# An encoder trunk in fp32 pairs on one core: where the sums of the adaLN blocks, their loads, one set of transposes and the bias copies stand

## The chip, the core and the metric

The kernel runs on one core of a Trainium2 chip. The metric is the device time of one launch in microseconds (us), the median of three runs. Engines are named as in the profile: PE is TensorE, DVE VectorE, ACT ScalarE, POOL GpSimd, SP the engine that issues nearly all DMAs here.

## The reference

Two layers work on 512 tokens of width 1024. A vector `mod` of six blocks (1024 wide each) is made per layer from the conditioning vector `c`; it scales and shifts the input of each half of a layer and gates its output.

```python
c_act = jax.nn.silu(c)
for l in range(DEPTH):
    mod = (c_act @ w_ada[l] + b_ada[l])[:, None, :]
    sh_a, sc_a, g_a, sh_m, sc_m, g_m = jnp.split(mod, 6, axis=-1)
    h = x * (1.0 + sc_a) + sh_a
    proj = h @ w_in[l]
    a_q, a_k, a_v, b_cq, b_ckv, b_kr, c_q, c_k, c_v = jnp.split(proj, IN_SPLITS, axis=-1)
    y_a = dilated_mixture(...)   # A: 4 heads, windows, shared relative-position bias
    y_b = mla_attention(...)     # B: 4 heads, low-rank q and kv, rotary part of 32
    y_c = axial_gqa(...)         # C: 8 query heads on 2 kv heads, rms norm, 2-D rope
    y = jnp.concatenate([heads_to_seq(y_a), heads_to_seq(y_b), heads_to_seq(y_c)], -1) @ w_o[l]
    x = layer_norm(ALPHA * x + (1.0 + g_a) * y, ln1_g[l], ln1_b[l])
    h = x * (1.0 + sc_m) + sh_m
    y = jnp.square(jax.nn.relu(h @ w1[l])) @ w2[l]
    x = layer_norm(ALPHA * x + (1.0 + g_m) * y, ln2_g[l], ln2_b[l])
```

`w_ada` has 6144 columns a layer, the hidden width of the MLP is 4096, and everything is fp32.

## The kernel before

**Products.** Every fp32 operand is split into a high part of type fp32r and the rest, a low part, and a product is three matmuls (`three`, L1790 to L1792): high by high, low by high, high by low. Weights come in slabs of 128 rows by up to 512 columns into a ring of eight slots (`slab_raw`). ACT copies a slab to `slab_hi`, DVE writes the difference to `slab_lo`, and PE may then use it. When PE has used a slot (`slab_free`), SP loads the next slab into it.

**Stages of a layer.** Slabs are numbered 0 to 63 before the MLP, eight to a chunk: QA (C queries), QKV (the rest of the C queries, C keys and values), B_CQ (16 to 23), B_CKV (24 to 31), A_V (32 to 39, the value chunk), A_QK (40 to 47), and two chunks of w_o (48 to 63). Then come eight groups of the MLP of 16 slabs each (8 of w1, 8 of w2). Between A_QK and w_o stands the attention, 64 units of one head and 128 queries: heads C, then A, then B.

**C queries.** `cst` holds C's queries and keys, one tile of 128 tokens after the other. DVE puts the rotary positions and the norm on each tile (`rope_tile`, which ends in the multiply of L1268): tiles 0 and 1 after the splits 27 and 30, tiles 2 and 3 after the splits 35 and 38. POOL computes the norms' roots for it. After the value chunk PE turns the queries by 16 transposes (L1973, job `tc`). ACT copies each of the four result banks in two halves to `qC`, and DVE writes the low halves (L1306). Then PE turns C's keys and B's queries (L1982, job `tk`). The first product of A_QK takes the banks of `tc`, so that it must wait until both ACT and DVE have read them (`bank_free`); `tk` takes the banks of the value chunk, which ACT's copies to `vA` free.

**adaLN sums.** Half a block of `mod` (512 columns, here called a block) is a sum of eight pieces on DVE, `ada_sum += w_ada[k] * c[k]` (L1091), of 128 x 512 each. Its weights come in two loads of 1 MB into the two halves of `ada_w`; a half may be loaded when the sum before has used it, and SP waits for that (`ada_half`) with every later DMA of its queue behind it. A table, `ADA_LOADS`, says after which slab of layer 0 each half is loaded. In layer 0 block 0 is summed before slab 16 is split, block 1 piece by piece with the splits of B_CQ, block 2 in two parts around the low halves of `qC` and the splits of A_QK, block 3 just before the split of slab 48, blocks 4 and 5 after the attention. The gate of the MLP (two blocks) is summed in the first step of the MLP of its own layer, and layer 0's other steps sum the blocks of layer 1.

**Order.** Each engine runs its own list in the order in which the code issues it; semaphores tie the lists. Nothing is reordered, so an instruction that waits holds everything behind it on its engine.

**Bias.** The relative bias of the A heads is a row per head in DRAM (`scratch`). Sixteen DMAs spread it to 128 rows, four a head, one after each of the slabs 24 to 39; `band` loads read them after slab 55. The A heads need the first two bands at unit 32.

## Time and profile before

| what | us |
|---|---|
| median of three runs | 1343.76 (1343.13 to 1343.97) |
| the profiled execution's own time | 1341.76 |
| its span | 1340.0 |
| PE busy / DVE busy / ACT busy / POOL busy in it | 1299.1 / 972.2 / 603.3 / 317.2 |

The span is from the first to the last recorded instruction; 1.76 us lie around it. The shares of the chain that ended last are PE 77%, DVE 12%, ACT 5%, DMA 3%. PE's busy time is modelled for pipelined matmuls, so it counts a matmul that overlaps its neighbour as busy to its end: the starts in the timeline say more. One product of 128 x 512 starts 0.227 us after the one before in the MLP groups (timeline of PE), one of 128 x 256 0.12 us. The two ends of the kernel are not touched by the change; the stretches that are lie between 57 and 155, 297 and 392, 755 and 815, and 949 and 1045 us.

### The profile page before, as it was taken

Reading aid. Unit: us, or ns where it says so; the run is one execution under the profiler, and the core shown is the slowest. Engines: PE = TensorE matmul, PEld = TensorE weight load, DVE = VectorE, ACT = ScalarE, POOL = GpSimd, SP = SyncE. Lnnn points to the kernel's source line nnn. Section 1 sums busy time; section 2 is a strip of 40 time slices with the busy share of each in tenths; the row PEclk is TensorE's granted clock in tenths of the full one; section 3 lists DMA queues with packets and bytes.
Section 4 is the critical chain, followed back from the end, with each engine's and each line's share of the span. In section 5 each row is a group of like instructions: output and inputs, shape, how many; then the busy total and the mean of one; then the engine's idle time right before and its main releaser. Section 6 shows DMA issues by size and latency. Waiting matters only on the chain.

```text
span 1340.0 us, 19979 instructions
## 1 busy us (share of the span) xinstructions
PE 1299.1 (97%) x6888; PEld 1106.5 (83%) x6888; DVE 972.2 (73%) x1646; ACT 603.3 (45%) x1244; POOL 317.2 (24%) x428
## 2 busy tenths in 40 slices
PE   7998999999999999999999999999999999999996
PEld 5897797988878888888879977888897888888885
DVE  6779898867787867876674668997679456544678
ACT  4465889824323222212255668995263222221321
POOL 0041376603010110010030506774130010001005
PEclk9999999999999999999999999999999999999998
DMA  9774100142644664462224330010335333323322
GB/s 360 282 233 143 57 1 28 64 154 68 234 159 158 224 206 146 172 225 88 85 69 151 113 122 1 15 46 24 118 124 181 97 95 97 100 94 95 101 94 102
DMA packets 89217, 165.09 MB, mean 123 GB/s; under 512 B 8435, under 2 KB 19059, under 8 KB 89132
## 3 DMA queue, kind: packets, MB, share of 16 engines
q1 hardware_dynamic: 88980, 163.71, 36.7%
q8 instruction: 50, 0.82, 0.2%
q14 instruction: 35, 0.29, 0.1%
q10 hardware_dynamic: 152, 0.28, 0.1%
HBM read 161.84 MB, written 4.21 MB: 124 GB/s over the span
## 4 chain that ended last, share of the span: by engine, by line
PE 77%; DVE 12%; ACT 5%; DMA 3%; POOL 1%; issue 1%; SPq 0%; DVEq 0%; ACTq 0%
PE bank L1790 23%; PE bank L1792 22%; PE bank L1791 22%; PE bank L2070 4%; DVE ada_sum L1091 2%; DMA ada_b<-in_b_ada 1%; PE bank L2054 1%; PE bank L1729 1%; DMA slab_raw<-in_w 1%; DVE stats L1453 1%; DVE sqr L1436 1%; PE bank L2046 1%; PE bank L2045 1%; DVE ada_sum L1118 1%; DVE h_lo L1540 1%
## 5 line engine op out<-in xcount | busy, mean ns | idle before, releaser
L1790 PE MATMUL bank<-hT_hi,slab_hi 128*128 128x512 f32 (+1 forms) x640 | 236.6, 370 | 3.0 <-DVE qC L1306 3.0
L1792 PE MATMUL bank<-hT_hi,slab_lo 128*128 128x512 f32 (+1 forms) x640 | 235.4, 368 | 0.0
L1791 PE MATMUL bank<-hT_lo,slab_hi 128*128 128x512 f32 (+1 forms) x640 | 235.4, 368 | 0.0
L1532 DVE TENSOR_TENSOR slab_lo<-slab_raw,slab_hi 128x512 fp32r<-128x512 f32 x240 | 166.7, 741 | 86.8 <-ACT slab_hi L1035 64.6
L1790 PE MATMUL bank<-slab_hi,h_hi 128*128 128x512 f32 x512 | 200.5, 392 | 1.9 <-DVE slab_lo L1532 1.9
L1792 PE MATMUL bank<-slab_hi,h_lo 128*128 128x512 f32 x512 | 199.3, 389 | 0.0
L1791 PE MATMUL bank<-slab_lo,h_hi 128*128 128x512 f32 x512 | 199.2, 389 | 0.0
L1790 PE MATMUL bank<-slab_hi,hT_hi 128*128 128x384 f32 (+3 forms) x448 | 154.2, 344 | 7.9 <-DVE slab_lo L1194 4.5
L1792 PE MATMUL bank<-slab_hi,hT_lo 128*128 128x384 f32 (+3 forms) x448 | 151.5, 338 | 0.0
L1791 PE MATMUL bank<-slab_lo,hT_hi 128*128 128x384 f32 (+3 forms) x448 | 151.5, 338 | 0.0
L1790 PEld LDWEIGHTS bank<-hT_hi,slab_hi 128*128 128x128 f32 x640 | 120.6, 188 | 25.3 <-DVE qC L1306 5.6
L1792 PEld LDWEIGHTS bank<-hT_hi,slab_lo 128*128 128x128 f32 x640 | 120.6, 188 | 20.1
L1791 PEld LDWEIGHTS bank<-hT_lo,slab_hi 128*128 128x128 f32 x640 | 120.7, 189 | 19.5
L694 ACT ACTIVATE slab_hi<-slab_raw 128x512 fp32r<-128x512 f32 (+3 forms) x144 | 75.0, 548 | 104.6 <-DMA slab_raw<-in_w_o 57.6
L1194 DVE TENSOR_TENSOR slab_lo<-slab_raw,slab_hi 128x512 fp32r<-128x512 f32 (+3 forms) x128 | 71.7, 590 | 66.5 <-ACT slab_hi L694 66.4
L1790 PEld LDWEIGHTS bank<-slab_hi,h_hi 128*128 128x128 f32 x512 | 96.1, 188 | 24.2 <-issue 4.1
L1792 PEld LDWEIGHTS bank<-slab_hi,h_lo 128*128 128x128 f32 x512 | 96.1, 188 | 20.2
L1791 PEld LDWEIGHTS bank<-slab_lo,h_hi 128*128 128x128 f32 x512 | 96.1, 188 | 19.8 <-issue 0.2
L1091 DVE SCALAR_TENSOR_TENSOR ada_sum<-ada_w,c_col,ada_sum 128x512 f32<-128x512 f32 x140 | 107.1, 765 | 5.3
L1565 DVE TENSOR_TENSOR acc<-bank,acc 128x512 f32<-128x512 f32 x96 | 59.6, 682 | 63.0 <-PE bank L1792 63.0
L633 POOL TENSOR_TENSOR smax<-smax,mone 128x1 f32<-128x1 f32 x120 | 68.9, 574 | 134.1 <-ACT prob L963 133.6
L1790 PEld LDWEIGHTS bank<-slab_hi,hT_hi 128*128 128x128 f32 x448 | 85.0, 190 | 15.9 <-ACT slab_hi L694 5.0
(224 smaller groups left out, 2453.5 us busy)
## 6 DMA issues: line engine op xcount, KB each, us to landing
slab_raw<-in_w SPq DMA_DIRECT2D x256, 256.0 KB, 2.8
ada_w<-in_w_ada SPq DMA_DIRECT2D x42, 1024.0 KB, 7.3
slab_raw<-in_w_in SPq DMA_DIRECT2D x48, 192.0 KB, 4.6
slab_raw<-in_w_o SPq DMA_DIRECT2D x32, 256.0 KB, 2.7
boot_w<-in_w_ada SPq DMA_DIRECT2D x6, 1024.0 KB, 11.8
slab_raw<-in_w_in SPq DMA_DIRECT2D x16, 256.0 KB, 2.7
band<-bias_rows SPq DMA_DIRECT2D x8, 448.0 KB, 4.4
slab_raw<-in_w_in SPq DMA_DIRECT2D x16, 144.0 KB, 2.1
```

What stands on the lines that cost most here:

```text
L633: after(step(pool.tensor_tensor(smax[:, u % 4, 2:3], smax[:, u % 4, 1:2], mone[:, 0:1], ALU.pow)))
L694: act.activation(slab_hi[:, slot, 0:width], slab_raw[:, slot, 0:width], ACT.Copy).then_inc(slab_hi_done, 1)
L1091: return dve.scalar_tensor_tensor(out=dst, in0=ada_w[:, k // 4, k % 4, :], scalar=c_col[:, 1, k:k + 1], in1=ada_b[:, :] if k == 0 else dst ...
L1118: ins = dve.scalar_tensor_tensor(out=dst, in0=src, scalar=c_col[:, 1, k:k + 1], in1=dst, op0=ALU.mult, op1=ALU.add)
L1194: dve.tensor_tensor(slab_lo[:, slot, 0:width], slab_raw[:, slot, 0:width], f32(slab_hi[:, slot, 0:width]), ALU.subtract).then_inc(slab_lo_ ...
L1436: dve.tensor_tensor(sqr[:, t % 2, :], src[:, :], gate[:, n, 512 * j:512 * j + 512], ALU.mult).then_inc(evac_dve, 1)
L1532: dve.tensor_tensor(slab_lo[:, slot, :], slab_raw[:, slot, :], f32(slab_hi[:, slot, :]), ALU.subtract).then_inc(slab_lo_done, 1)
L1565: dve.tensor_tensor(dst, set_[t][:, :], dst, ALU.add).then_inc(evac_dve, 1)
L1790: pe.matmul(dst, a_hi, w_hi, start=first, stop=False)
L1791: pe.matmul(dst, a_hi, w_lo, start=False, stop=False)
L1792: return pe.matmul(dst, a_lo, w_hi, start=False, stop=last)
L2070: ins = pe.transpose(t_bank(u)[:, k * P:(k + 1) * P], prob[:, u % 4, k * P:(k + 1) * P], ident[:, :])
```

## The change

1. Layer 0: block 1's pieces stand with the splits of A_V (32 to 39) instead of those of B_CQ (16 to 23). All of block 2 stands after the split of slab 47. The loads move accordingly: after slabs 28, 31, 42, 46, 50 and 52.
2. The sixteen bias copies stand together behind slab 55, ahead of the band loads.
3. Both layers: PE turns the C queries between the sixth and the seventh slab of the value chunk. ACT copies three of the four turned banks before it copies the values, and the fourth after.
4. Both layers: the first block of the MLP's gate is summed ahead of the MLP loop: two pieces before the last low halves of `hT`, one after the second of them, five with and after the splits of w2 that precede the loop. Its two loads are issued right after the loads of `lnrow`, ahead of the first slab of w1. The first step of the loop keeps only the second block.

```diff
-ADA_LOADS = {20: [2], 21: [3], 32: [4], 36: [5], 47: [6, 7], 55: [8, 9], 56: [10], 57: [11]}
+ADA_LOADS = {28: [2], 31: [3], 42: [4], 46: [5], 50: [6], 52: [7], 55: [8, 9], 56: [10], 57: [11]}
@@ SP
-                    if l == 0 and 24 <= i < 40:
-                        h, part = divmod(i - 24, 4)
-                        if i == 24:
-                            sp.wait_ge(band_out, 16)
-                        sp.dma_start(scratch[h, 32 * part:32 * part + 32, :],
-                                     scratch[h, P:P + 1, :].broadcast_to([32, 1024])).then_inc(band_wide, 16)
@@
                     if l == 0 and i == 55:
+                        sp.wait_ge(band_out, 16)
+                        for h in range(4):
+                            for part in range(4):
+                                sp.dma_start(scratch[h, 32 * part:32 * part + 32, :],
+                                             scratch[h, P:P + 1, :].broadcast_to([32, 1024])).then_inc(band_wide, 16)
                         sp.wait_ge(band_wide, 256)
@@
+                own_at = LAST_AT if l else GATES_AT
+                for half in range(2):
+                    wait_apart(sp, ada_half, own_at * 2 + (half - 1))
+                    ada_load(l, slice(512 * 10, 512 * 11), half)
+
                 w1_slabs(0, l * SLABS + PRE + 1, 0)
@@ group_slabs
-                    for half in range(2):
+                    for half in range(0 if first else 2):
                         wait_apart(sp, ada_half, at * 2 + (half - 1))
                         ada_load(lay, cols[0], half)
@@ ACT
-                slab_job_done(A_V)
-                for t in range(TT):
-                    evac(vA[:, t, :], banks(JOB["av"])[t][:, 0:256])
                 for b in range(4):
+                    if b == 3:
+                        slab_job_done(A_V)
+                        for t in range(TT):
+                            evac(vA[:, t, :], banks(JOB["av"])[t][:, 0:256])
                     act.wait_ge(bank_ready, l * B_LAYER + ready_before("tc") + b + 1)
@@ DVE
                 for k in range(8):
                     split(16 + k, 384)
-                    if l == 0:
-                        ada(1, k)
@@
                 for k in range(8):
                     split(32 + k, 256)
+                    if l == 0:
+                        ada(1, k)
@@
-                if l == 0:
-                    for k in range(4):
-                        ada(2, k)
@@
                 if l == 0:
-                    for k in range(4, 8):
+                    for k in range(8):
                         ada(2, k)
@@
+                def own_gate(k):
+                    if k == 0:
+                        dve.wait_ge(mod_ready, own_at - 1)
+                    if k % 4 == 0:
+                        dve.wait_ge(ada_in[k // 4], (own_at + (1 - AHEAD)) * (16 if k else 32))
+                        dve.wait_ge(ada_half, own_at * 2 + k // 4)
+                    else:
+                        settle()
+                    ins = ada_piece(k, 0)
...
+                for k in range(2):
+                    own_gate(k)
                 for k in range(8):
                     ht_low("lns", k)
+                    if k == 1:
+                        own_gate(2)
@@
                 for k in range(4):
                     split_at(k, l * SLABS + (PRE + 8 + k + 1))
+                    own_gate(3 + k)
+                own_gate(7)
@@ mlp_step
-                    if block is not None:
+                    if block is not None and not first:
                         ada_next(block, 0)
@@ PE
-                def chunk_job(job, chunk, width):
+                def chunk_job(job, chunk, width, between=None):
                     free_after(job)
                     for k in range(8):
+                        if k == 6 and between is not None:
+                            between()
@@
-                chunk_job("av", A_V, 256)
-                free_after("tc")
-                for b in range(4):
...
+                def turn_c():
+                    free_after("tc")
+                    for b in range(4):
+                        for t in range(TT):
+                            if b == 0:
+                                pe.wait_ge(c_roped, l * TT + t + 1)
+                            ins = pe.transpose(...)
+                        ins.then_inc(bank_ready, 1)
+
+                chunk_job("av", A_V, 256, turn_c)
```

The list of PE at the end of layer 0's value chunk before the change (products of 128x256, then the transposes of `cst`, which hold C's queries and keys, and of `cq`, B's queries):

```order
L1790 MATMUL bank<-slab_hi,hT_hi 128x256
L1791 MATMUL bank<-slab_lo,hT_hi 128x256
L1792 MATMUL bank<-slab_hi,hT_lo 128x256
L1973 MATMUL bank<-ident,cst 128x128 x16
L1982 MATMUL bank<-ident,cst 128x128 x4
L1982 MATMUL bank<-ident,cq 128x128 x12
```

And the same engine after the change, around the sixteen transposes of the queries:

```order
L1815 MATMUL bank<-slab_hi,hT_hi 128x256
L1816 MATMUL bank<-slab_lo,hT_hi 128x256
L1817 MATMUL bank<-slab_hi,hT_lo 128x256
L2001 MATMUL bank<-ident,cst 128x128 x16
L1815 MATMUL bank<-slab_hi,hT_hi 128x256
```

The sixteen transposes now stand 24 products (two slabs) earlier, with two slabs of the value chunk behind them.

DVE in layer 0's value chunk before the change, from the multiply that ends rope tile 2 to the split of slab 39 (`rt` are rope's intermediate tiles):

```order
L1268 TENSOR_TENSOR cst<-rt_106,rms 128x640
L1194 TENSOR_TENSOR slab_lo<-slab_raw,slab_hi 128x256 x3
L1250 TENSOR_TENSOR rt_106<-cst,ropeC 128x512
L1253 TENSOR_TENSOR rt_107<-cst,ropeC 128x16x16 x2
L1250 TENSOR_TENSOR rt_106<-cst,ropeC 128x128
L1253 TENSOR_TENSOR rt_107<-cst,ropeC 128x4x16 x2
L1264 TENSOR_TENSOR rt_106<-rt_106,rt_107 128x640
L1268 TENSOR_TENSOR cst<-rt_106,rms 128x640
L1194 TENSOR_TENSOR slab_lo<-slab_raw,slab_hi 128x256
```

And after it, from the end of rope tile 2 to the start of rope tile 3:

```order
L1271 TENSOR_TENSOR cst<-rt_106,rms 128x640
L1199 TENSOR_TENSOR slab_lo<-slab_raw,slab_hi 128x256
L1096 SCALAR_TENSOR_TENSOR ada_sum<-ada_w,c_col,ada_sum 128x512
L1199 TENSOR_TENSOR slab_lo<-slab_raw,slab_hi 128x256
L1096 SCALAR_TENSOR_TENSOR ada_sum<-ada_w,c_col,ada_sum 128x512
L1199 TENSOR_TENSOR slab_lo<-slab_raw,slab_hi 128x256
L1096 SCALAR_TENSOR_TENSOR ada_sum<-ada_w,c_col,ada_sum 128x512
L1253 TENSOR_TENSOR rt_106<-cst,ropeC 128x512
```

A piece of block 1 now follows each split, three of them between the two rope tiles.

## Rows read from the trace of the kernel before

**Rows 1.** PE's waits in total: releaser, us in total, times, longest us.
```profile
PE bank L1790 <- DVE slab_lo L1194: 4.5, 2, 2.4
...
PE bank L1790 <- DVE qC L1306: 3.0, 6, 0.7
```

**Rows 2.** Timeline of PE at 64 us: start, duration, instruction, [idle, releaser].
```profile
64.39 0.34 PE L1792 MATMUL bank<-slab_hi,hT_lo 128*128 128x384 f32 x1
...
67.12 0.41 PE L1790 MATMUL bank<-slab_hi,hT_hi 128*128 128x384 f32 x1 [2.39 <-DVE slab_lo L1194]
```

**Rows 3.** Timeline of DVE at 65 us.
```profile
65.76 0.75 DVE L1091 SCALAR_TENSOR_TENSOR ada_sum<-ada_w,c_col,ada_b 128x512 f32<-128x512 f32 x1 [5.66 <-DMA ada_b<-in_b_ada]
```

**Rows 4.** Timeline of PE, layer 0, value chunk's end and first A_QK product.
```profile
104.35 0.28 PE L1792 MATMUL bank<-slab_hi,hT_lo 128*128 128x256 f32 x1
...
106.77 0.53 PE L1790 MATMUL bank<-slab_hi,hT_hi 128*128 128x256 f32 x1 [2.14 <-DVE slab_lo L1194]
...
113.24 0.47 PE L1790 MATMUL bank<-hT_hi,slab_hi 128*128 128x512 f32 x1
```

**Rows 5.** Timeline of DVE, layer 0, in the value chunk.
```profile
94.33 0.43 DVE L1194 TENSOR_TENSOR slab_lo<-slab_raw,slab_hi 128x256 fp32r<-128x256 f32 x1 [0.74 <-ACT slab_hi L694]
...
102.33 0.42 DVE L1194 TENSOR_TENSOR slab_lo<-slab_raw,slab_hi 128x256 fp32r<-128x256 f32 x1 [3.07 <-ACT slab_hi L694]
...
105.46 0.83 DVE L1268 TENSOR_TENSOR cst<-rt,rms 128x640 f32<-128x640 f32 x1
```

**Rows 6.** Window: PE, PEld, DVE, ACT, POOL busy (count), granted clock, DMA share, GB/s.
```profile
100.00:120.00 20.00, 16.48 (x103) 14.44 (x102) 17.08 (x32) 15.51 (x38) 3.58 (x8) 0.91 0.43 134
```

**Rows 7.** Timeline of PE, layer 1, value chunk, transposes, first A_QK product.
```profile
755.31 0.28 PE L1790 MATMUL bank<-slab_hi,hT_hi 128*128 128x256 f32 x1
...
766.81 1.91 PE L1973 MATMUL bank<-ident,cst 128*128 128x128 f32 x16
...
770.27 0.48 PE L1790 MATMUL bank<-hT_hi,slab_hi 128*128 128x512 f32 x1
```

**Rows 8.** Timeline of DVE, layer 1: last multiply of rope tile 3.
```profile
762.30 0.83 DVE L1268 TENSOR_TENSOR cst<-rt,rms 128x640 f32<-128x640 f32 x1
```

**Rows 9.** Timeline of ACT, layer 1: value copies, first C head copies.
```profile
767.02 1.21 ACT L698 ACTIVATE vA<-bank 128x256 f32<-128x256 f32 x4 [3.55 <-PE bank L1792]
...
768.09 2.44 ACT L886 ACTIVATE qC<-bank 64x512 fp32r<-64x512 f32 x4
```

**Rows 10.** Timeline of DVE, layer 0, between the sums and the attention.
```profile
129.98 5.55 DVE L1091 SCALAR_TENSOR_TENSOR ada_sum<-ada_w,c_col,ada_sum 128x512 f32<-128x512 f32 x7
...
139.14 0.68 DVE L1333 SCALAR_TENSOR_TENSOR hT_hi<-bank,hT_hi 64x512 fp32r<-64x512 f32 x1 [1.20 <-ACT hT_hi L907]
...
152.94 1.41 DVE L1368 TENSOR_TENSOR k_lo<-kC,k_hi 64x512 fp32r<-64x512 f32 x2 [0.93 <-ACT k_hi L934]
```

**Rows 11.** DMA issues, 40 to 112 us: bytes each, median us to landing.
```profile
ada_w<-in_w_ada SPq DMA_DIRECT2D x5, 1024.0 KB, 8.4
...
bias_rows<-bias_rows SPq DMA_DIRECT2D x16, 128.0 KB, 2.9
```

**Rows 12.** Timeline of DVE, layer 0, before the last low halves of hT.
```profile
332.03 0.29 DVE L1202 CAST hT_hi<-tmp 128x256 fp32r<-128x256 f32 x1 [2.11 <-ACT tmp L711]
```

**Rows 13.** Timeline of PE, MLP: first w2 and w1 products of groups.
```profile
367.27 0.39 PE L1790 MATMUL bank<-slab_hi,h_hi 128*128 128x512 f32 x1
...
391.86 0.39 PE L1790 MATMUL bank<-hT_hi,slab_hi 128*128 128x512 f32 x1
...
413.62 0.39 PE L1790 MATMUL bank<-slab_hi,h_hi 128*128 128x512 f32 x1
...
437.20 0.39 PE L1790 MATMUL bank<-hT_hi,slab_hi 128*128 128x512 f32 x1
...
1020.15 0.39 PE L1790 MATMUL bank<-slab_hi,h_hi 128*128 128x512 f32 x1
...
1044.68 0.39 PE L1790 MATMUL bank<-hT_hi,slab_hi 128*128 128x512 f32 x1
```

More of the change, by code:

```diff
@@ L520, in two @@
                     return [slice(512 * n, 512 * n + 512), slice(512 * n + 512, 512 * n + 1024)]
[L522 removed]
+                group_slabs(0, l, own_at, two(10), True)
                 if l < DEPTH - 1:
@@ L1578, in ada_next, with mlp_step @@
                             ins.then_inc(ada_half, 1)
-                def mlp_step(gm, u, steps_at, relu_at, block=None):
+                def mlp_step(gm, u, steps_at, relu_at, block=None, first=False):
                     group_steps[0] = 0
@@ L1600, in mlp_step @@
                     add_up(ff_sets(u)[2], 1, gm, base_at + (RING + PRE + 24))
-                    assert group_steps[0] == (BUSY if block is not None else QUIET)
-                BUSY, QUIET = 20, 8
-                mlp_step(0, 0, 0, relus_at(l, 0), LAST_AT if l else GATES_AT)
-                mlp_step(1, 1, BUSY, relus_at(l, 1), NEXT_AT if l < DEPTH - 1 else None)
+                    assert group_steps[0] == (FIRST if first else BUSY if block is not None else QUIET)
+                BUSY, FIRST, QUIET = 20, 14, 8
+                mlp_step(0, 0, 0, relus_at(l, 0), own_at, True)
+                mlp_step(1, 1, FIRST, relus_at(l, 1), NEXT_AT if l < DEPTH - 1 else None)
                 each = BUSY if l < DEPTH - 1 else QUIET
@@ L1966, in _ @@
                 chunk_job("bckv", B_CKV, 288)
[L1967 to L1975 removed]
+                def turn_c():
[4 more added lines that the diff above has]
+                                pe.wait_ge(c_roped, l * TT + t + 1)
+                            ins = pe.transpose(banks(JOB["tc"])[b][:, t * P:(t + 1) * P],
+                                               cst[:, t, b * P:(b + 1) * P], ident[:, :])
+                        ins.then_inc(bank_ready, 1)
+                chunk_job("av", A_V, 256, turn_c)
                 for b in range(4):
```

18 lines of the change are left out of this document (8 added, 10 removed).

## The prediction, made before the changed kernel was run

> **What bounds the kernel now.** I read the page first: PE is busy 97% of the span and carries 77% of the chain that ended last, so an edit is worth what it takes from PE's idle time, or from a chain that PE waits for. The list of waits of PE came next. It has 4.5 us for low halves of slabs before the MLP, in two waits, and 3.0 us for the low halves of C's queries, in six waits, three a layer [rows 1]. Then I read the timeline at each wait, by starts and not by busy time.
>
> In layer 0 PE stands from 64.39 to 67.12 us, where the next product would normally start 0.17 us later: 2.56 us lost [rows 2]. DVE is the cause. It waited 5.66 us with the first piece of block 1 for that piece's weights, and the split that PE needs stands right behind [rows 3]. In the value chunk PE stands again from 104.35 to 106.77, for the split of slab 39, which DVE writes only after rope tile 3 [rows 4, 5]. Over these 20 us the granted clock averages 0.91 [rows 6]. It has two levels, so 0.09 / 0.5 x 20 = 3.6 us ran at 1.2 GHz and 1.8 us of PE's work was lost. From there to the attention, DVE and ACT run nearly without gaps, and their chain sets when the attention starts. In the MLP only the first group of a layer loses time.
>
> **The change, part by part.**
>
> Block 1 out of the splits 16 to 23 (layer 0). DVE no longer meets that wait there [rows 3]. The high half of slab 17 was ready well before, so the split follows at once: 2.6 us gained. The loads of slabs 19 to 23 also leave the shadow of 2 MB of `w_ada`. The reduction for C's norms starts earlier, so POOL's roots should not be late.
>
> Block 1 into the value chunk, and the turn (layer 0). PE's slab of 128 x 256 takes (766.81 - 755.31) / 8 = 1.44 us [rows 7]. Seven slabs ended at 104.47, so the chunk started at 94.4; 2.6 us earlier is 91.8, and six slabs end at 100.4. There PE now waits for rope tile 3. DVE ended the split of slab 35 at about 94.7 [rows 5], now 92.1. A piece of a block takes 5.55 / 7 = 0.79 [rows 10], a split 0.36, a rope tile 106.29 - 102.67 = 3.6 [rows 5]. From 92.1: one piece, rope tile 2, three times a split and a piece, rope tile 3 = 0.8 + 3.6 + 3.4 + 3.6 = 11.4, so 103.5. Today's wait of 3.07 us for ACT before slab 38's split [rows 5] is what the pieces fill. PE waits 2.7 us instead of 2.3: the wait has moved and is not gone. Thirteen transposes, two slabs, a short wait for ACT's first value copy (0.4) and 16 transposes of `tk` follow, 1.5 + 2.9 + 0.4 + 1.8 us: A_QK starts at 110.1 at full clock and at 111.9 if the clock falls as it does now. Today it starts at 113.24 [rows 4] and then loses 1.4 to 1.5 us of idle time to the low halves of `qC` [rows 1], about 2.3 with the slow restarts. Those are written now while PE turns `tk`: DVE is through its splits of 40 and 41 at about 106.7 and needs 8 x 0.72 = 5.8 us, so the last is ready at 112.5, when PE asks for it at 112.2 or 113.9. PE's gain by the end of A_QK is 113.24 + 2.3 - 111.9 = 3.6, or 5.1 at full clock, bounded below by 0 (the DVE stretch not shorter) and above by 6.5 (no wait at the turn).
>
> From there to the attention. The same pieces and splits stand on DVE, and it has no gap. Its stretch starts 1.9 us earlier. Behind it two waits of DVE for ACT, 1.20 and 0.93 us, and about 0.5 us of small ones disappear [rows 10], since ACT now comes first (it waits for PE alone, and the w_o slabs are no longer held until block 2 is summed). That makes 4.5 us. If the clock falls, the last `qC` halves come 1.4 us later and 3.1 remain, less than PE's 3.6. Which of the two? PE stood for 2.1 to 2.4 us twice in this stretch; after the wait of rows 2 the clock stayed up, after that of rows 4 it fell. The place is the same and so is the length, so I take the fall: 3.2 us for layer 0 up to the attention. The Trainium skill ("TensorE: Matmul & The Clock Gate", section "HAM oscillation — how this bites in real kernels") says that a wait inside a run of matmuls makes the clock fall, and the work after each wait starts slow. By it the turn pays the fall again, and layer 0 gets the 3.2; rows 2 against rows 4 show that not every wait here does so.
>
> The loads for blocks 2 and 3 wait in SP's queue with slabs 43 to 55 behind them. Block 2's second load goes out when block 1 is summed, 20 us before it is needed. Block 3's halves go out when the halves of block 2 are summed; between the second half and the piece that needs it lie 4 + 4 pieces' worth of work (five `u_lo`, four pieces: 6.2 us), as today, against a landing of 8.4 us at the median of the busy stretch [rows 11]. Today the sum shows no gap there with eight slabs queued too. I cost it at 0, up to 2 us.
>
> Bias copies behind slab 55. Sixteen issues of about 0.5 us, and 2.9 us to land [rows 11]: done by about 145. The bands are read from unit 32 on, halfway through the attention. Cost 0; nothing that PE needs stands behind them. The gain is a quieter queue while slabs 24 to 39 load, which bound nothing.
>
> The turn in layer 1. No pieces are in the way. PE ends six slabs at 755.31 + 8.6 = 763.95, rope tile 3 ends at 763.13 [rows 7, 8]: no wait. ACT copies three banks in 6 x 0.61 us [rows 9] while PE does the last two slabs, then the values (1.21 us), then the fourth bank. PE loses about 0.4 us at `tk` for the value copies and saves the three waits for `qC`, 1.5 us of idle time [rows 1] and some 0.7 us of slow restarts: 1.8 us, bounds 0 and 2.5. DVE has room in this layer, so ACT's chain and the attention follow in full.
>
> The gate's first block ahead of the loop, both layers. It takes 8 x 0.79 = 6.3 us off DVE in the first step, where w2 slabs were held by a load that waited for that sum. The w2 half of the first group took 391.86 - 367.27 = 24.59 us, that of the second, with the same two gate products, 437.20 - 413.62 = 23.58: 1.0 us to gain. In layer 1 it took 1044.68 - 1020.15 = 24.53, so 0.95 [rows 13]. The eight pieces are hidden where they go: two in DVE's idle 2.11 us before the last low halves, three in the gaps between the splits before the loop, where DVE waits for each slab's high half, one between low halves that are ready ahead of PE, two in the wait for the first relu (the first gap in [rows 12]). If none of the cover held, 6.3 us a layer would move onto DVE, of which PE would see what exceeds its 2 us of slack, at most 4.3 us. The two loads go out behind slab 63, while SP waits for the first free slot, and DMA is near idle: 0.
>
> Sum: 3.2 + 1.0 + 0.95 + 1.8 = 6.95. The profiled execution took 1341.76, so 1334.8; the median of the runs is 2.0 above it, 1343.76, so 1336.8.
>
> **Rivals.** *The clock stays up at the turn.* Rows 2 speak for it. Layer 0 then gives 4.5: 8.25 in all, 1335.5.
>
> *DVE becomes the bound in layer 0.* DVE is already busy 17.08 of 20 us between 100 and 120 [rows 6], and 6.3 us more go in just before. If the pieces find no gap in the value chunk (the wait of 3.07 us then belongs to something the pieces also wait for, or POOL's roots are late), rope tile 3 ends at about 106, PE's wait grows to 5 us and layer 0 gives nothing. Left are 3.75: 1340.0.
>
> *Slower: the first load of block 1 lands late.* It now goes out behind slab 28. That slab's load follows PE's use of slab 20, five slabs of 12 x 0.173 us after the chunk's start at 62.3, so at about 73. The piece stands behind the split of slab 32 and is wanted at about 88. DVE would hold splits and both rope tiles behind the piece; each microsecond after 88 is a microsecond of PE at the turn, with slabs 38 and 39 behind it. It outweighs the gains of 7 us from 95 on and is over 0.2% slower from 98 on, for example 1347 at 98.3. Today the same kind of load keeps DVE 5.66 us [rows 3] and lands in 8.4 us at the median, which gives 81.4, 6 us ahead; that speaks against it. The Trainium skill ("DMA: Bandwidth & Descriptors", section "Queues, rings and completion order") says that each DMA engine takes the descriptors of a queue in ring order; by it slabs 29 and 30 wait for this megabyte, not it for them, and the sum stays.
>
> **How the numbers follow.** My forecast 0.45, the clock up 0.27, DVE as the bound 0.17, slower 0.04; the remaining 0.07 are gains of another size, mostly smaller. The forecast's own range, with 0 to 2 us for block 3's load and 1.3 to 2.3 for layer 1, is 1335.8 to 1338.5. The range of 8 in 10 reaches from 1334.3 (clock up, and layer 1 at its upper bound) to 1340.3, the DVE case. About 0.2%, 2.7 us, is what a measurement of this kernel can tell from no change. Faster by more: 0.90; within it: 0.06; slower: 0.04.
>
> **What would show it.** No wait of PE at about 64 us. A wait of 2 to 3 us inside layer 0's value chunk for the transposes, `cst` from DVE as the releaser, and a granted clock of 0.5 behind it for some 3 us. No wait for `qC` in either layer. The first score 3 to 4.5 us earlier in layer 0, and 1.5 to 2 more in layer 1. First w2 halves of 23.6 us in both layers. It is wrong if PE waits over 4 us at the turn, if the attention of layer 0 starts less than 2 us earlier, if the first group of a layer still takes over 24.3, or if a new wait on a w1 slab shows before the loop.

## The result, and the profile after

The changed kernel takes 1335.17 us (median of five runs, 1332.21 to 1336.51) against 1343.13 before (the median of five runs here; the prediction started from three, 1343.76): a ratio of 0.9937, 95% interval 0.9926 to 0.9949, 8 us faster. In a later series of five it took 1331.97 against 1342.46, ratio 0.9925 (0.9911 to 0.9939). The forecast was 1336.8, and its rival with the clock up had 1335.5. The profiled execution took 1333.23 us, and its span is 1331.5, 8.5 below that of before.

The list of PE's waits of the kernel after (releaser, us in total, times, longest):

```profile
PE bank L2075 <- ACT prob L968: 3.0, 2, 1.9
...
PE bank L2001 <- DVE cst L1271: 2.3, 1, 2.3
PE bank L2100 <- POOL prob L638: 2.3, 6, 0.8
...
PE bank L2012 <- ACT vA L702: 1.3, 2, 0.7
...
PE bank L2075 <- ACT vB L702: 0.8, 1, 0.8
...
PE bank L1815 <- DVE slab_lo L1555: 0.2, 1, 0.2
```

The 4.5 us for `slab_lo` and the 3.0 us for `qC` [rows 1] have gone. In their place stand one wait for `cst`, two short ones for the value copies, and in layer 0 one for `vB` ahead of the first score. The last row was a longer one before, with two waits more, for the splits of the MLP loop:

```profile
PE bank L1790 <- DVE slab_lo L1532: 1.9, 3, 0.8
```

PE in layer 0, from the turn to the first product of A_QK (start, duration, instruction, [idle, releaser]), and the first score, which stood at 152.48 before:

```profile
100.54 0.49 PE L2001 MATMUL bank<-ident,cst 128*128 128x128 f32 x3
103.31 1.64 PE L2001 MATMUL bank<-ident,cst 128*128 128x128 f32 x13 [2.27 <-DVE cst L1271]
...
108.47 0.66 PE L2012 MATMUL bank<-ident,cst 128*128 128x128 f32 x4 [0.66 <-ACT vA L702]
...
110.19 0.48 PE L1815 MATMUL bank<-hT_hi,slab_hi 128*128 128x512 f32 x1
...
148.16 0.47 PE L2075 MATMUL bank<-k_hi,qC 128*128 128x512 f32 x1 [0.81 <-ACT vB L702]
```

And DVE in the same stretch: the first piece of block 1, the multiply that ends rope tile 3, and the low halves of `qC`:

```profile
88.58 0.75 DVE L1096 SCALAR_TENSOR_TENSOR ada_sum<-ada_w,c_col,ada_b 128x512 f32<-128x512 f32 x1
...
102.42 0.82 DVE L1271 TENSOR_TENSOR cst<-rt,rms 128x640 f32<-128x640 f32 x1
...
106.28 5.73 DVE L1308 TENSOR_TENSOR qC<-bank,qC 64x512 fp32r<-64x512 f32 x8
```

The first piece has no wait in brackets: its load was there. Against [rows 4, 5] rope tile 3 ends at 103.24 instead of 106.29, and the `qC` halves run without a gap. The window from 100 to 120 us (PE, PEld, DVE, ACT, POOL busy, granted clock, DMA share, GB/s) of the kernel after differs from [rows 6] above all in the clock, 1.00 against 0.91, and in DVE's busy time, 19.44 us against 17.08:

```profile
100.00:120.00 20.00, 17.07 (x105) 14.96 (x105) 19.44 (x36) 14.31 (x27) 0.72 (x1) 1.00 0.49 173
```

In layer 1 the turn starts at once (rows of PE, beside [rows 7]):

```profile
758.11 1.91 PE L2001 MATMUL bank<-ident,cst 128*128 128x128 f32 x16
...
763.54 0.66 PE L2012 MATMUL bank<-ident,cst 128*128 128x128 f32 x4 [0.66 <-ACT vA L702]
...
765.26 0.48 PE L1815 MATMUL bank<-hT_hi,slab_hi 128*128 128x512 f32 x1
```

The first w2 halves of the MLP, beside [rows 13]:

```profile
361.88 0.39 PE L1815 MATMUL bank<-slab_hi,h_hi 128*128 128x512 f32 x1
...
385.48 0.39 PE L1815 MATMUL bank<-hT_hi,slab_hi 128*128 128x512 f32 x1
...
1012.19 0.39 PE L1815 MATMUL bank<-slab_hi,h_hi 128*128 128x512 f32 x1
...
1035.78 0.39 PE L1815 MATMUL bank<-hT_hi,slab_hi 128*128 128x512 f32 x1
```

They take 23.60 and 23.59 us, where they took 24.59 and 24.53.

**A ruler for all runs.** The medians of kernels that differ by 1 us overlap, so I compared stretches of PE's timeline. The attention's column runs from its first score to the first product of w_o, the one of layer 1 from the layer's first product to its w_o. Zero is the product that waits for the second half of the starting `aff` (at 43.30 us before, 43.48 after); everything ahead of it is the same in all kernels. In us:

| kernel | zero at | to the first score | attention, layer 0 | first w2 half | layer 1 to its w_o | first w2 half, layer 1 |
|---|---|---|---|---|---|---|
| before | 43.30 | 109.18 | 120.03 | 24.59 | 239.01 | 24.53 |
| after | 43.48 | 104.68 | 118.82 | 23.60 | 236.86 | 23.59 |
| after, profiled again | 45.03 | 106.05 | 118.82 | 23.59 | 237.48 | 23.61 |
| turn put back | 43.16 | 105.61 | 119.47 | 23.59 | 239.14 | 23.61 |
| sums put back | 43.40 | 109.91 | 120.04 | 23.59 | 237.41 | 23.59 |
| gate put back | 43.25 | 104.72 | 118.82 | 24.56 | 236.86 | 24.71 |
| bias put back | 42.26 | 104.25 | 118.86 | 23.61 | 237.34 | 23.60 |
| turn alone, on before | 43.29 | 111.20 | 119.51 | 24.56 | 236.85 | 24.59 |

From zero to PE's last product the changed kernel gains 8.83 us: 4.50 + 1.21 + 0.99 + 2.15 + 0.94 in these five columns, less 0.96 in all else, of which 0.56 lie between 385 and 682 us and come in no other profile of a changed kernel. "The whole" means this stretch below.

**The fourth score.** PE writes three scores and then waits for ACT to read the first. Before, that took longer, since DVE still wrote `k_lo` when the first score was there (its last pair waited 0.93 us for ACT [rows 10]) and reached the first maximum 1.79 us after the first score, in the changed kernel 1.10. So the fourth score comes 3.42 us after the first before and 2.73 us after it in the changed kernel:

```profile
155.90 0.50 PE L2045 MATMUL bank<-k_hi,qC 128*128 128x512 f32 x1 [1.88 <-ACT prob L963]
```
```profile
150.89 0.50 PE L2075 MATMUL bank<-k_hi,qC 128*128 128x512 f32 x1 [1.11 <-ACT prob L968]
```

These 0.69 us stand in the column of the attention, though they belong to the chain ahead of it: to the fourth score layer 0 gains 5.19 us.

**Falls of the clock.** The granted clock falls in some executions for a few microseconds at the start of an attention. The column of layer 0's attention has it before, with the turn put back and with the sums put back; the kernel with the turn alone has the later fourth score and no fall, 119.51 us, which is 0.69 above 118.82. The rest of before's 1.21, 0.52 us, is the fall. In layer 1 the column splits at the first score. Before, and with the turn put back, the layer reaches it after 121.5 us, every kernel with the early turn after 119.7 to 120.0. From there to the w_o slabs it takes 116.9 to 117.0 us without a fall and 117.4 to 117.6 with one. Windows from 800 to 820 us, of before, the changed kernel, and the changed kernel profiled again:

```profile
800.00:820.00 20.00, 17.46 (x90) 13.84 (x90) 16.09 (x28) 17.36 (x39) 6.20 (x10) 0.91 0.15 59
```
```profile
800.00:820.00 20.00, 16.89 (x116) 13.90 (x115) 15.79 (x27) 16.59 (x41) 13.32 (x21) 1.00 0.00 1
```
```profile
800.00:820.00 20.00, 17.26 (x106) 14.64 (x105) 15.84 (x26) 16.52 (x40) 11.13 (x18) 0.91 0.00 1
```

So of layer 1's 2.15 us, 1.64 are the turn and 0.51 a fall that the first profile of the changed kernel happened not to have and its second had.

### The profile page after: what moved, and what is told of

The parts are those of the page before. It is cut to its first block, busy times and chain, and to the rows that moved or that the text cites. A ratio compares the mean times of both kernels' runs of the same rounds, so it can differ in the third digit from the quotient of the medians.

```text
span 1331.5 us, 19979 instructions
## 1 busy us (share of the span) xinstructions
PE 1293.5 (97%) x6888; PEld 1103.4 (83%) x6888; DVE 972.4 (73%) x1646; ACT 602.6 (45%) x1244; POOL 319.4 (24%) x428
## 4 chain that ended last, share of the span: by engine, by line
PE 77%; DVE 11%; ACT 4%; POOL 3%; DMA 3%; issue 2%; SPq 0%; DVEq 0%; ACTq 0%; POOLq 0%
PE bank L1815 23%; PE bank L1817 22%; PE bank L1816 22%; PE bank L2100 4%; DVE ada_sum L1096 2%; DVE slab_lo L1199 1%; PE bank L2084 1%; DVE stats L1455 1%; POOL rms L601 1%; DVE sqr L1438 1%; PE bank L1754 1%; DVE ada_sum L1123 1%; DMA ada_b<-in_b_ada 1%; PE bank L2075 1%; PE bank L2076 1%
## 5 line engine op out<-in xcount | busy, mean ns | idle before, releaser
L1044 ACT ACTIVATE relu<-bank 128x512 f32<-128x512 f32 x56 | 32.0, 598 | 141.6 <-PE bank L1817 87.5
```

The lines of the kernel that those rows point to most:

```text
L1044: act.activation(relu[:, f % 2, :], ff_sets(u)[0][f][:, :], ACT.Relu).then_inc(evac_act, 1)
```

## The experiments

All ratios are to the kernel before on the same chip.

**The turn put back** (in the changed kernel, both layers).

```diff
-                chunk_job("av", A_V, 256, turn_c)
+                chunk_job("av", A_V, 256)
+                free_after("tc")
+                for b in range(4):
...
```

with ACT's `vA` copies ahead of its loop over the turned banks again.

> The changed kernel with the turn of the C queries put back behind the value chunk, and ACT's value copies back ahead of the first head copies, in both layers; all else as changed. My theory (the early turn gives a gain of its own): in layer 0 PE waits 2 us for slab 39's split behind rope tile 3 instead of for the transposes, then waits three times for the low halves of qC, 1.4 us of idle time; layer 1 gets its three waits back, 1.5 to 2 us. Together 3 to 4 us slower than the changed kernel, about 1338.7. Rival (in layer 0 DVE's chain sets the start of the attention whatever PE's order is): layer 0 gives nothing, only layer 1 moves, 1.5 to 2 us, about 1337, and the first score of layer 0 starts where it does in the changed kernel, at 148 us.

1335.89 us, ratio 0.9940 (0.9926 to 0.9953). PE in layer 0, at the split of slab 39 and in A_QK:

```profile
103.22 0.35 PE L1814 MATMUL bank<-slab_hi,hT_hi 128*128 128x256 f32 x1 [1.38 <-DVE slab_lo L1198]
...
109.54 0.51 PE L1814 MATMUL bank<-hT_hi,slab_hi 128*128 128x512 f32 x1 [0.41 <-DVE qC L1307]
...
111.22 0.50 PE L1814 MATMUL bank<-hT_hi,slab_hi 128*128 128x512 f32 x1 [0.71 <-DVE qC L1307]
...
112.66 0.50 PE L1814 MATMUL bank<-hT_hi,slab_hi 128*128 128x512 f32 x1 [0.48 <-DVE qC L1307]
```

The kinds of wait are those of my theory. Slab 39's is 1.38 us instead of 2, and the three for `qC` are 1.60 together instead of 1.4. A_QK even starts 1.7 us earlier (65.03 after zero against 66.71), yet the first score comes 0.93 us later. Layer 1 gives 2.28, of which 1.64 come up to its first score; the rest, and the 0.65 in layer 0's attention, is a fall of the clock in each attention of this profile. The whole is 2.64 us, short of the 3 to 4 and above the rival's 2; the two parts up to the first scores, 0.93 and 1.64, are what the turn gives. The medians of the two kernels differ by 0.7 us only, less than they can tell.

**The sums put back** (blocks 1 and 2, and `ADA_LOADS`, as before).

```diff
                 for k in range(8):
                     split(16 + k, 384)
+                    if l == 0:
+                        ada(1, k)
```

> The changed kernel with the pieces of blocks 1 and 2 and the w_ada loads back where the kernel before has them. My theory: the wait of 2.6 us at 64 us returns; rope tile 3 again ends at about 106.3, since ACT's split of slab 38 sets it and not the pieces, so the turn waits 3 us although no piece stands before it, and the first score of layer 0 starts 3 to 4.5 us later than in the changed kernel: about 1338.5 to 1339.5. Rival (PE's wait at 64 us only trades places with the wait of 2.3 us at the turn): rope tile 3 is early without the pieces, the turn does not wait, and the sum is within 0.5 us of the changed kernel, 1335.5.

1339.04 us, ratio 0.9966 (0.9954 to 0.9977). PE's wait at 64 us and the turn, then ACT's wait for POOL's roots:

```profile
67.81 0.41 PE L1818 MATMUL bank<-slab_hi,hT_hi 128*128 128x384 f32 x1 [2.98 <-DVE slab_lo L1199]
...
107.21 1.64 PE L2004 MATMUL bank<-ident,cst 128*128 128x128 f32 x13 [1.44 <-DVE cst L1273]
```
```profile
92.84 0.62 ACT L861 ACTIVATE cq<-cq,rms 128x384 f32<-128x384 f32 x1 [3.84 <-POOL rms L601]
```

The first score comes 5.2 us later than in the changed kernel, and by the end 6.0. The rival is out: without the pieces in the value chunk rope tile 3 is not early but 4.0 us later, counted from zero.

Two things that I had not priced stand behind it. One is the wait at 64 us itself: POOL gets C's reductions late (its first root starts at 78.12 instead of 73.49), and ACT scales `cq` late (92.84 instead of 88.39). But ACT catches up: it stands idle again before slab 37. That is the other: it waits for that slab's load, and the second load of block 2 went out just ahead of it in SP's queue. Before the change it was the same. ACT in the run and, before, ACT and SP:

```profile
99.24 0.42 ACT L698 ACTIVATE slab_hi<-slab_raw 128x256 fp32r<-128x256 f32 x1 [2.38 <-DMA slab_raw<-in_w_in]
```
```profile
98.38 0.42 ACT L694 ACTIVATE slab_hi<-slab_raw 128x256 fp32r<-128x256 f32 x1 [3.14 <-DMA slab_raw<-in_w_in]
```
```profile
90.74 0.58 SPq L378 DMA_DIRECT2D ada_w<-in_w_ada  x1
91.43 0.44 SPq L384 DMA_DIRECT2D slab_raw<-in_w_in  x1
```

Before the change the megabyte landed at 98.04 us and the slab, 6.9 us after its issue, at 98.35. ACT has 3.5 us of its own work between slab 37 and slab 38, and rope tile 3 stands behind slab 38's split: that is where DVE's wait of 3.07 us [rows 5] came from. In the changed kernel the same load goes out at 106.78, and slab 37 lands at 91.0, 2.1 us after its issue. By ACT's idle time the place of this load is worth 2.4 of the 4.0 us here (an estimate; no run moves the load alone).

PE's clock also fell behind its longer wait at 64 us, which it had not done before the change. Rope tile 3 is 0.8 us later from zero than it was before the change, so not all of the 4.0 us is due to the edit.

**The gate put back.** The first block's eight pieces and two loads stand in the first step and the first group again.

```diff
-                mlp_step(0, 0, 0, relus_at(l, 0), own_at, True)
+                mlp_step(0, 0, 0, relus_at(l, 0), LAST_AT if l else GATES_AT)
```

> The changed kernel with the first block of the MLP's gate back in the first step of the loop and its loads back in the first group. My theory: the first w2 halves take 24.6 us again in both layers instead of 23.6, nothing else moves before them: 2.0 us slower, 1337.1. Rival (the eight pieces ahead of the loop cost DVE something that PE sees before the loop): the stretch from 300 to 362 us gets shorter when they go, and the kernel is only 0 to 1 us slower.

1333.76 us, ratio 0.9927 (0.9913 to 0.9940). The halves take 24.56 and 24.71, so 0.96 and 1.12 us come back, as forecast. The pieces start at 324 us in the changed kernel. From the last transpose ahead of them (312.49 us) to the first w2 product it takes 49.39 us in both profiles of the changed kernel and without the pieces: they cost nothing there. The median is not the forecast 1337.1, and the whole is only 0.87 us longer than in the first profile of the changed kernel. The 0.56 us between 385 and 682 us are missing here; the chance differences of single executions are as large as this part. The 2.1 us rest on the two stretches alone.

**The bias copies put back.**

```diff
+                    if l == 0 and 24 <= i < 40:
+                        h, part = divmod(i - 24, 4)
...
+                        sp.dma_start(scratch[h, 32 * part:32 * part + 32, :],
+                                     scratch[h, P:P + 1, :].broadcast_to([32, 1024])).then_inc(band_wide, 16)
```

> The changed kernel with the sixteen bias copies back between the loads of slabs 24 to 39. My theory: no engine waits for them at either place, 0 us, 1335.2. Rival (they crowd the queue in which the slabs, the two loads of block 1 and the first of block 2 stand, and DMA moves 2 MB more in that stretch): DVE gets a wait for ada_w or ACT one for slab_raw between 75 and 105 us and the turn comes up to 2 us later, 1337.

1332.43 us, ratio 0.9920 (0.9906 to 0.9933). No new wait for `ada_w` or `slab_raw`; the rival's loss is out. The span is 2.4 us shorter, and 1.22 of it lie ahead of zero, where nothing differs; 0.45 come between zero and the turn. I took it up again in the last run.

**The turn alone, on the kernel before.**

> The kernel before with only the early turn of the C queries (both layers) and ACT's value copies after three of the four turned banks. Undone alone in the changed kernel this part was worth 2.6 us, 0.9 to 1.6 of them in layer 0. My theory: in layer 0 it is worth less without the moved sums, since rope tile 3 still ends at 106 to 107 us and block 2's first four pieces still stand ahead of the low halves of qC, so PE gets its waits for qC back whatever the order: 0 to 0.7 us there and 1.6 in layer 1, about 2 us faster than the kernel before. Rival (the parts are independent): 2.6 us.

1341.34 us, ratio 0.9991 (0.9983 to 1.0000): 1.2 us faster by the ratio, with an interval from 0 to 2.3 that leaves out the rival's 2.6. In layer 1 this profile gains 2.16 us, 1.62 of them up to the first score; the rest is the clock, which did not fall here. In layer 0 it loses 2.02 us up to the first score. Rope tile 3 ends at 108.33 us, PE stands longer in front of it than it stood for slab 39, and the clock falls:

```profile
108.39 1.74 PE L1977 MATMUL bank<-ident,cst 128*128 128x128 f32 x13 [3.08 <-DVE cst L1269]
```

The window from 100 to 120 us of this run:

```profile
100.00:120.00 20.00, 15.97 (x109) 14.57 (x108) 15.50 (x30) 16.71 (x44) 3.58 (x8) 0.91 0.51 164
```

That loss is not the turn's. It begins at 64 us, where this program is still the same as before. The wait there was a little longer than the 2.39 us of [rows 2], and here the clock fell behind it (PE at 64 us, and the window from 60 us, which had 1.00 before):

```profile
67.29 0.41 PE L1791 MATMUL bank<-slab_hi,hT_hi 128*128 128x384 f32 x1 [2.60 <-DVE slab_lo L1195]
```
```profile
60.00:80.00 20.00, 17.40 (x92) 17.11 (x91) 12.11 (x21) 10.67 (x26) 2.26 (x3) 0.91 0.71 253
```

PE starts the value chunk 1.80 us later from zero than before. So it frees the slots later, block 2's load and slab 37 behind it land 2.0 us later, and rope tile 3 ends 2.05 us later: all of it ahead of the turn. From there to the first score nothing is gained and nothing lost. That is within my theory's 0 to 0.7 us for layer 0, and layer 1's 1.62 is its 1.6. So the parts are not independent, as far as one profile tells: the early turn gives 0 us in layer 0 on the kernel before and 0.93 with the sums moved.

**Block 1's loads six and four slabs later.**

```diff
-ADA_LOADS = {28: [2], 31: [3], 42: [4], ...
+ADA_LOADS = {34: [2], 35: [3], 42: [4], ...
```

> The changed kernel with the two loads of block 1 issued after slabs 34 and 35 instead of 28 and 31. The first piece is wanted at 88.6 us; the load would go out at about 86 us and land 4 to 8 us later, at 90 to 94. My theory (each microsecond after 88.6 is one of PE at the turn): DVE waits 2 to 6 us for ada_w, the turn comes as much later, the kernel is 2 to 6 us slower than the changed one, 1337 to 1340. Rival (DVE has slack for it behind the turn): the turn is later but the first score of layer 0 is not, less than 1 us.

1334.97 us, ratio 0.9939 (0.9925 to 0.9954). The load went out at 85.92, and the piece started 1.4 us late against zero (DVE, then PE at the turn):

```profile
91.28 0.75 DVE L1096 SCALAR_TENSOR_TENSOR ada_sum<-ada_w,c_col,ada_b 128x512 f32<-128x512 f32 x1 [1.54 <-issue]
```
```profile
105.16 3.04 PE L2001 MATMUL bank<-ident,cst 128*128 128x128 f32 x13 [2.67 <-DVE cst L1271]
```

The turn itself came only 0.54 us later, since ACT's chain had left DVE some room; the first score 1.72 later, of which about 1.4 is the clock that fell behind PE's longer wait (what a fall at the turn costs in the changed kernel profiled again, below). My rule "a microsecond for a microsecond" was wrong. The slower rival of the prediction had more than the 6 us of distance that I gave it: the load is there within 5.4 us of its issue here, not 8.4, and in the changed kernel it goes out at 73.60 for a piece at 88.58, which leaves 9.6 us.

**Block 1's pieces early.**

```diff
+                    if l == 0 and k == 5:
+                        for n in range(8):
+                            ada(1, n)
```

in the loop over slabs 16 to 23, with the loads after slabs 20 and 21 and no pieces in the value chunk.

> The changed kernel with block 1 loaded after slabs 20 and 21 as in the kernel before, but its eight pieces standing together between the splits of slabs 21 and 22, where DVE stands idle for 6.9 us. My theory: what hurt in the kernel before was not the load but that the split of slab 17 stood behind it. The pieces run from 65.7 to 72 us, the reductions for C's norms start at 73, the turn waits about 0.5 us instead of 2.3, the low halves of qC come 1.8 us earlier: 1.5 to 2 us faster than the changed kernel. Rival (the norms' roots on POOL and ACT's chain of scaled tiles set rope tile 3, as in the run with the sums put back): the reductions are a little later, the turn still waits over 1.5 us, and the gain is under 0.5 us or the kernel slower.

1336.40 us, ratio 0.9954 (0.9941 to 0.9967). The turn waits 0.85 us and comes 1.09 earlier, but `tk` now waits for the value copies, which ACT reaches only after six head copies:

```profile
102.01 1.64 PE L2002 MATMUL bank<-ident,cst 128*128 128x128 f32 x13 [0.85 <-DVE cst L1274]
...
108.62 0.66 PE L2013 MATMUL bank<-ident,cst 128*128 128x128 f32 x4 [2.11 <-ACT vA L702]
```

The first score is 0.36 us later than in the changed kernel, so my 1.5 to 2 us missed. ACT was held by POOL's last root, 1.42 us (it scales the last tile of `ckv` at 102.39 instead of 100.76): the rival's chain, at another place, and its turn waits less than the rival said.

**The turn parted**: twelve transposes where the sixteen stood, four behind the eighth slab.

```diff
-                def turn_c():
+                def turn_c(bs=range(3)):
...
                 chunk_job("av", A_V, 256, turn_c)
+                turn_c(range(3, 4))
```

> The changed kernel with only twelve of the sixteen transposes between the sixth and the seventh slab; the four of the last bank stand behind the eighth, where PE otherwise waits 0.66 us for ACT's first value copy. My theory: they fill that wait (0.5 us of work that is needed anyway) in both layers: 0.5 us a layer, 1.0 us faster. Rival (in layer 0 DVE's low halves of qC are next): the last two of them come later and PE waits for them in A_QK, 0 to 0.5 us in all.

1335.08 us, ratio 0.9940 (0.9928 to 0.9952). It moved A_QK by 0.24 us in layer 0 and by nothing in layer 1. The wait at `tk` is still 0.65, where my theory had it filled: ACT's own work from the turn on sets it, not PE's.

**The changed kernel again, and three versions on top of it.** The value copies after two banks instead of three (`if b == 2`), with the parted turn; then also block 1 early; then also the bias copies put back.

> The changed kernel once more, so that the three others stand beside it on the same chip. My theory on its size: the prediction's layer 0 hangs on whether the granted clock falls after PE's wait at the turn, and that varies from run to run; the median is 1333 to 1336, and if the clock falls at the turn in this profile, the transposes and the slabs behind it take 1.4 us longer. Rival (the clock always stays up at the turn, the spread comes from the start of the kernel): again 1.00 in the window from 100 to 120 us.

1331.97 us, ratio 0.9925 (0.9911 to 0.9939); I had expected 1333 to 1336. In this profile the clock fell at the turn, after nearly the same wait (2.34 us, 2.27 in the first profile). PE at the turn, and this profile's windows from 20 and from 100 us:

```profile
104.92 2.67 PE L2001 MATMUL bank<-ident,cst 128*128 128x128 f32 x13 [2.34 <-DVE cst L1271]
```
```profile
20.00:40.00 20.00, 20.00 (x109) 18.90 (x109) 13.91 (x26) 12.50 (x23) 0.00 (x0) 0.83 0.89 328
...
100.00:120.00 20.00, 17.19 (x105) 15.59 (x105) 18.95 (x37) 14.69 (x28) 2.00 (x5) 0.91 0.53 187
```

The first profile of the same kernel had this in the window from 20 us:

```profile
20.00:40.00 20.00, 20.00 (x120) 19.45 (x120) 15.43 (x28) 12.51 (x23) 0.00 (x0) 0.91 0.91 330
```

From the turn to A_QK it takes 8.31 us instead of 6.88: the fall costs 1.4. Of the rival, its clock at the turn is out and its start holds: the start of the kernel varies by itself, with zero at 42.26 where the window from 20 to 40 us has clock 1.00, at 43.48 with 0.91 and at 45.03 with 0.83.

> The changed kernel with the turn parted (the four transposes of the last bank behind the eighth slab) and ACT's value copies after two of the turned banks instead of three. My theory: with the turn parted alone PE still waited 0.66 us at tk, since ACT came to the value copies only after six head copies and a split, 3.9 us of its own work from the turn on. After four head copies it is there before PE is: no wait at tk, 0.5 to 0.8 us a layer, 1.0 to 1.5 us faster than the changed kernel. Rival (DVE's low halves of qC become late by the 1.2 us of the value copies): a wait for qC in A_QK takes it back, 0 to 0.5 us.

1331.34 us, ratio 0.9920 (0.9906 to 0.9934). The wait at `tk` is gone in both layers, and layer 1 reaches A_QK 0.62 us sooner. But the first score comes only 0.16 us sooner, and the layer to its w_o takes 236.77 us against 236.86 (neither profile has a fall in that attention): under 0.1 us is left. In layer 0 the clock fell, so that its share can't be read.

> The same with block 1's pieces early, between the splits of slabs 21 and 22. Alone that let the turn come 1.1 us earlier, and ACT's late value copies took it back at tk. My theory: with the value copies sooner the 1.1 us is kept: 1.0 to 1.5 us faster than the run without it, 2.5 us faster than the changed kernel, about 1332.5 if that takes 1335. Rival (the first score of layer 0 waits for ACT's vB, which hangs on ACT's own chain): tk comes 1 us sooner, the first score does not, under 0.3 us.

1332.26 us, ratio 0.9923 (0.9910 to 0.9936), and not 2.5 us faster than the changed kernel. A_QK starts 0.89 us earlier than in the changed kernel; the first score 0.32, since it waits 0.93 us for DVE's `k_lo`:

```profile
147.46 0.47 PE L2078 MATMUL bank<-k_hi,qC 128*128 128x512 f32 x1 [0.93 <-DVE k_lo L1371]
```

The rival holds in kind: ahead of the attention ACT's and DVE's chains are next, here DVE's `k_lo` and not `vB`.

> The same with the sixteen bias copies back between slabs 24 and 39. Undone alone in the changed kernel the kernel was 1.05 us shorter from the second half of its start on, of which 0.45 came before the turn and the rest in places that have nothing to do with the bias. My theory: the copies cost nothing at either place and the 1 us was chance, 0 plus or minus 0.5 us against the run before this one. Rival (they do cost something behind slab 55): again 0.5 to 1.0 us faster, and already at the turn.

1332.19 us, ratio 0.9921 (0.9908 to 0.9934). Against the run before it the turn is 0.23 us later and the end 0.17 later, counted from zero. With the sums moved the bias copies cost nothing at either place; the 1 us was chance. On the sums' old place no run isolates them. With the turn alone, where they stand between the loads, block 2's second load took 7.5 us to land; with the sums put back, where they do not, 6.4, and rope tile 3 was 1.3 us earlier from zero. The clock had fallen at 64 us in both.

No version is faster than the changed kernel on the same chip by more than the intervals.

## Why the prediction was right

The measured gain, 8.0 us between the medians, is nearer to the rival with the clock up (8.25) than to the forecast (6.95). Most of the mechanism held, one link of it was not seen, and the clock decided about 2 to 3 us in ways that a single profile cannot settle.

**Wait at 64 us (2.6).** Right: the value chunk starts at 91.92 us, forecast 91.8. Putting the sums back costs 5.2 us at the first score, but that holds more than this wait: 4.0 us at rope tile 3, of which an estimated 2.4 by the place of block 2's load and a part by a fall of the clock. How the rest divides between the wait, the later roots and block 2's first pieces ahead of the `qC` halves was not tried.

**Rope tile 3 and the turn.** Forecast: tile 3 ends at 103.5 and PE waits 2.7 us; measured 103.24 and 2.27. A_QK at 110.1 with the clock up; measured 110.19. The value copies cost 0.66 us at `tk`, not 0.4. The forecast added up DVE's work and said that the pieces fill the 3.07 us for ACT before slab 38's split. It did not ask what ACT waited for. That was slab 37 behind the load of block 2, and as far as the sums put back show, ACT came before DVE only because the change also moved this load. The number is right with a condition that the prediction did not name.

**Layer 0 to the first score: 3.2 if the clock falls, 4.5 if it stays up.** The step that missed in the first profile is "so I take the fall": there the clock stayed up, the forecast's sign of 0.5 behind the turn did not show, and the gain was 109.18 - 104.68 = 4.50. The second profile had the fall and gave 109.18 - 106.05 = 3.13. Both sizes were right, and the same program does both; the rival "the clock stays up" is the other half of the same case. That the forecast took the right half for some executions is luck.

**The attention of layer 0: forecast nothing, measured 1.21.** 0.69 us of it is the fourth score. The forecast had this gain in its sum of DVE's chain (the wait of 0.93 us that goes) but looked for it at the first score, and there PE now waits 0.81 us for `vB`. The other 0.52 us is a fall of the clock (0.90 from 150 to 160 us before, 1.00 in both profiles of the changed kernel). Among fourteen profiles the stretch takes 118.8 to 118.9 us in seven and 119.3 to 120.0 in the others, and all but one of those (the turn alone) show a fall in the window from 150 us. Three of them are versions of the changed kernel with its waits at this place, so the change does not rule the fall out.

**MLP, 1.0 and 0.95.** Measured 0.99 and 0.94, and again by putting the part back. The pieces are hidden as forecast.

**Layer 1's turn: 1.8.** Measured 1.64 up to the first score, and 1.64 by putting it back. The 2.15 and 2.28 of the table have a fall of the clock in them.

**Loads of blocks 2 and 3, bias copies: 0.** No wait of DVE for `ada_w` up to the attention in the changed kernel; the bias copies go out from 132.6 to 143.1 us and the last lands at 146.0. The term for the loads was not 0 but a gain inside rope tile 3, as said above. Slabs do land behind a load that went out ahead of them, as the prediction had it: in the changed kernel the load of 79.84 us lands at 84.98 and the slab of 81.05 at 85.31.

The sum of 6.95 was 1.6 short of the 8.5 us between the two spans, and 1.9 short of the 8.83 from zero on: 1.30 for the clock at the turn, 0.69 for the fourth score, 0.52 and 0.51 for the clock in the two attentions, less 0.16 for layer 1's turn, 0.02 in the MLP and 0.96 lost elsewhere. Whether the kernel before meets falls more often can be asked of all executions on record: the granted clock averages 0.9925 over 39 of the kernel before and 0.9940 over 10 of the changed one. That is about 2 us of PE's time (an estimate, 0.0015 x 1335), uncertain by 0.9 us, so some of it seems to recur.

Of "DVE as the bound" nothing came: with the pieces in the chunk the wait at the turn is 2.3, not 5 us. But its condition, that the 3.07 us belong to something the pieces also wait for, is near to what the sums put back show: with block 2's load in its old place they belong to the queue.

## What to carry to other kernels

Before you fill an engine's idle time, ask what ends it, and follow that back until you reach the queue: here ACT's late split came from a megabyte that stood ahead of a slab. Where two edits meet at one wait, price them together: the early turn gave layer 0 nothing alone and 0.9 us with the sums moved. Before you lay a loss on an edit, look where it begins: the turn alone was 2.0 us late at the first score, and all of it came from a fall of the clock ahead of the edit. Below about 1.5 us compare stretches between fixed points of the trace rather than medians, and compare stretches with a fall of the clock only with others that have one.

## What the runs showed of the hardware

The granted clock after a stall of TensorE inside its stream, in fourteen profiles from 60 to 120 us: after idle times of 2.60, 2.67, 2.98 and 3.08 us it fell every time. After idle times between 2.0 and 2.4 us it fell in three cases (the turn in the second profile of the changed kernel, 2.34, and with the sooner value copies, 2.22; slab 39 before the change, 2.14) and stayed up in five, among them 2.39 at 64 us before the change. After shorter ones it never fell there. At the start of the attentions it also falls after shorter waits, of 1.1 to 1.9 and 0.5 to 0.8 us one behind the other: in six of the fourteen profiles in layer 0, at 0.5 to 0.7 us, and in eight in layer 1, at 0.4 to 0.6 us. The Trainium skill ("TensorE: Matmul & The Clock Gate", section "HAM oscillation — how this bites in real kernels") says that a wait inside a run of matmuls makes the clock fall and the work behind it start slow. Here the runs agree for the longer waits, and for the shorter ones the same program goes both ways.

The first 43 us vary by up to 3.1 us between executions (zero at 41.94 to 45.03), and the granted clock between 20 and 40 us goes with it: 1.00 in the two profiles below 42.3, 0.91 in those from 43.1 to 43.6, 0.83 or 0.84 in the three above 44.7. Between the two profiles of the changed kernel 1.55 of the 2.1 us lie there. Which of the two, the clock or the time, follows the other was not tried.

Two pieces of the gate's block that ran on DVE at 324 and 326 us, while POOL worked on 128 x 512 tiles, took 1.19 and 1.07 us instead of 0.75, and 1.18 and 1.06 in the second profile. POOL's last tile of that stretch took 1.00 us in both, and 0.69 in the kernel with the gate put back, where no piece runs beside it. So the piece slows POOL's tile; that POOL slows the piece fits, but was not tried.
